# Fetching token rows by index in place of one-hot products in a two-layer mixture-of-experts kernel

**Profiler page.** The page is one execution under the profiler, slowest core; times in us unless marked ns, Lnnn a source line. Parts: engine busy times, 40 slices in busy tenths (PEclk is TensorE's granted clock), DMA queues, the critical chain, the costliest instruction groups (busy, mean ns, idle before and its releaser), DMA issues.

```text
span 960.2 us, 11406 instructions
## 1 busy us (share of the span) xinstructions
PE 907.5 (95%) x4536; PEld 541.5 (56%) x4536; DVE 275.1 (29%) x735; ACT 181.0 (19%) x406; POOL 89.8 (9%) x77
## 2 busy tenths in 40 slices
PE   6999999998999999999899999999989999999993
PEld 5988858997474434444343776855644444434431
DVE  2455513456151111111111402433431111211114
ACT  2332121213021111111011112553201111101001
POOL 0020504542020000000000400000110000000001
PEclk9999999999999999999999999999999999999997
DMA  9933342002666979999999862202999799999981
GB/s 331 379 120 146 99 165 89 1 1 95 256 236 231 383 264 347 386 396 392 396 393 395 300 209 99 73 17 88 382 368 379 273 359 372 392 397 392 396 313 45
DMA packets 107801, 248.51 MB, mean 259 GB/s; under 512 B 4904, under 2 KB 5488, under 8 KB 107760
## 3 DMA queue, kind: packets, MB, share of 16 engines
q1 hardware_dynamic: 102768, 241.18, 68.1%
q0 software_dynamic: 1456, 5.26, 1.5%
q10 hardware_dynamic: 3536, 1.50, 0.6%
HBM read 246.87 MB, written 1.06 MB: 258 GB/s over the span
## 4 chain that ended last, share of the span: by engine, by line
PE 80%; DMA 11%; DVE 3%; SPq 3%; issue 2%; POOL 1%; ACT 0%; POOLq 0%; PEldq 0%; DVEq 0%
PE bank L824 19%; PE bank L550 15%; DMA ring<-in_moe_w_up 9%; PE bank L856 8%; PE bank L806 5%; PE bank L865 4%; PE bank L559 4%; PE bank L1035 3%; PE bank L762 3%; SPq L435 3%; PE bank L702 2%; PE bank L685 2%; PE bank L696 2%; PE bank L530 2%; PE bank L1023 1%
## 5 line engine op out<-in xcount | busy, mean ns | idle before, releaser
L824 PE MATMUL bank<-ring,arena 128*64 128x512 f32 x960 | 215.2, 602 | 13.4 <-DMA ring<-in_moe_w_up 13.4
L1081 ACT ACTIVATE arena<-bank 128x512 f32<-128x512 f32 (+4 forms) x148 | 72.6, 498 | 547.3 <-PE bank L824 232.6
L824 PEld LDWEIGHTS bank<-ring,arena 128*64 128x64 f32 x960 | 70.8, 138 | 147.6 <-issue 146.1
L550 PE MATMUL bank<-xT,ring 128*128 128x256 f32 x640 | 146.1, 385 | 1.6 <-DMA ring<-in_a_w_in 1.2
L550 PEld LDWEIGHTS bank<-xT,ring 128*128 128x128 f32 x640 | 120.8, 192 | 18.6 <-issue 1.5
L856 PE MATMUL bank<-ring,arena 128*64 128x512 f32 x448 | 101.7, 596 | 2.0 <-DVE arena L1710 2.0
L1864 POOL TENSOR_TENSOR xN<-xN,arena 128x512 f32<-128x512 f32 x14 | 19.9, 1434 | 589.0 <-DVE xN L1549 589.0
L1710 DVE COPY arena<-bank 64x512 f32<-64x512 f32 x32 | 22.2, 694 | 175.0 <-PE bank L856 175.0
L806 PEld LDWEIGHTS bank<-arena,xN 128*128 128x128 f32 x512 | 60.5, 192 | 8.3 <-issue 5.7
L856 PEld LDWEIGHTS bank<-ring,arena 128*64 128x64 f32 x448 | 31.2, 137 | 59.8 <-issue 56.0
L806 PE MATMUL bank<-arena,xN 128*128 128x128 f32 x512 | 62.5, 276 | 1.4 <-ACT arena L1081 1.4
(11 more groups left out here) (193 smaller groups left out, 830.9 us busy)
## 6 DMA issues: line engine op xcount, KB each, us to landing
ring<-in_moe_w_gate SPq DMA_DIRECT2D x30, 2048.0 KB, 15.0
ring<-in_moe_w_up SPq DMA_DIRECT2D x30, 2048.0 KB, 16.1
ring<-in_moe_w_down SPq DMA_DIRECT2D x28, 2048.0 KB, 17.3
ring<-in_a_w_in SPq DMA_DIRECT2D x8, 2048.0 KB, 21.1
ring<-in_b_w_kv SPq DMA_DIRECT2D x4, 2048.0 KB, 21.6
ring<-in_a_w_out SPq DMA_DIRECT2D x2, 2048.0 KB, 8.4
arena<-in_moe_w_gate SPq DMA_DIRECT2D x2, 2048.0 KB, 9.0
arena<-in_moe_w_up SPq DMA_DIRECT2D x2, 2048.0 KB, 15.8
```

Source lines behind the costliest of these rows:

```text
L550: last = pe.matmul(ps(name, i)[:, 0:T], slot(n)[:, kc, ct * P:(ct + 1) * P], xT[:, kc, :], start=kc == 0, stop=kc == KC - 1)
L824: last = pe.matmul(GU[par][64 * half:64 * half + 64, :], xeT[:, kc, par * CAP:(par + 1) * CAP], w[:, :, kc, 256 * half:256 * half + 256], ...
L1081: return act.activation(out_, in_, f, **kw)
```

**Starting point.**

| | us |
|---|---|
| median of three runs | 964.09 |
| profiled execution, span | 960.2 |
| TensorE matmul busy | 907.5 (95%) |
| weight loads into TensorE busy | 541.5 (56%) |
| VectorE busy | 275.1 (29%) |
| ScalarE busy | 181.0 (19%) |
| GpSimd busy | 89.8 (9%) |

**Task.**

```python
def grouped_moe(x, router_w, router_b, w_gate, w_up, w_down):
    ...                                  # softmax router, best group, two experts, weights in gate[b, t, e]
    y = jnp.zeros_like(x)
    for e in range(N_EXPERTS):
        h = jax.nn.silu(x @ w_gate[e]) * (x @ w_up[e])
        y = y + gate[..., e:e + 1] * (h @ w_down[e])
    return y

def reference(x, ...):
    for l in range(DEPTH):
        h = gated_deltanet_mixer(...) if l < N_A_LAYERS else diff_attention_mixer(...)
        x = layer_norm(DN_ALPHA * x + h, ln_w[l, 0], ln_b[l, 0])
        y = grouped_moe(x, router_w, router_b, moe_w_gate[l], moe_w_up[l], moe_w_down[l])
        x = layer_norm(DN_ALPHA * x + y, ln_w[l, 1], ln_b[l, 1])
    return x
```

**Modification.**

- For all pairs but the first, the gathered rows come from DRAM: GpSimd stores xN to a DRAM tensor (xrows, two stores of 512 KB per layer), and for each pair starts an indirect DMA that fetches 128 rows of 4 KB into xg; TensorE turns them with eight transposes.
- The indices and gates of all slots come from table products on TensorE, run once per layer after the first gate and up products, which read the one-hot matrices of all experts (Pall, made by two VectorE instructions). Four small VectorE copies take them from PSUM.
- The scatter matrix is built already turned (GT), by one VectorE comparison with a row of all token numbers, so that its transposes go. Slots with no token get index 0 and gate 0.
- xg lies where lnp lies, so that the loads of the norm rows are issued after the last gather.

```diff
+                def slot_tables():
+                    pe.wait_ge(s["P_built"], 2)
+                    for pair in range(NE // 2):
+                        for tt in range(TT):
+                            last = pe.matmul(XG[:, 17 * pair:17 * pair + 17],
+                                             Pall[:, tt, 2 * pair:2 * pair + 2, :].rearrange("p a b -> p (a b)"),
+                                             gate[:, tt, 0:NE + 1], start=tt == 0, stop=tt == TT - 1)
+                    last.then_inc(s["idx_done"], 1)
-                def tokens(half, to=XG):
+                def tokens(half):
                     for kc in range(4 * half, 4 * half + 4):
-                        for tt in range(TT):
-                            last = pe.matmul(to[:, (kc % 4) * P:(kc % 4 + 1) * P], xN[:, tt, kc * P:(kc + 1) * P],
-                                             Pb[:, tt, :], start=tt == 0, stop=tt == TT - 1)
+                        last = pe.transpose(XG[:, (kc % 4) * P:(kc % 4 + 1) * P], xg[:, kc * P:(kc + 1) * P], ident)
                     last.then_inc(s["gathered"], 1)
...
@@ turn_hidden
-                    if par == 1:
-                        pe.wait_ge(s["G_built"], pair + 1)
-                        for tt in range(TT):
-                            last = pe.transpose(GU[1][:, 256 + tt * P:256 + (tt + 1) * P], G2[:, tt, :], ident)
...
@@ scatter
+                    pe.wait_ge(s["G_built"], pair + 1)
...
-                        last = pe.matmul(Y[i][:, :], hTG[:, 1, 256 + tt * P:256 + (tt + 1) * P], ys[:, c * 512:(c + 1) * 512],
+                        last = pe.matmul(Y[i][:, :], GT[:, tt * P:(tt + 1) * P], ys[:, c * 512:(c + 1) * 512],
...
@@ two_experts, TensorE
                     if not last:
-                        pe.wait_ge(s["P_built"], pair + 2)
+                        if first:
+                            pe.wait_ge(s["idx_ready"], 1)
+                        pe.wait_ge(s["rows_ready"], 16 * pair + 16)
                         tokens(0)
...
                 gate_up(0, 0, base, 0)
+                slot_tables()
...
@@ VectorE
+                def take_tables():
+                    dve.wait_ge(s["idx_done"], 1)
+                    dve.tensor_copy(idx32[:, :], XG[:, NE:NE + 17 * (NE // 2):17])
+                    dve.tensor_copy(slot_tok, XG[:, NE:NE + 17 * (NE // 2):17])
+                    dve.tensor_copy(slot_gate[0:CAP, :], XG[0:CAP, 0:19 * (NE // 2):19])
+                    step(dve.tensor_copy(slot_gate[CAP:P, :], XG[CAP:P, 1:1 + 19 * (NE // 2):19]))
+                    dve.sem_inc(s["idx_ready"], 1)
+                def scatter_matrix(pair):
+                    dve.tensor_scalar(GT, every_tok, slot_tok[:, bass.ds(pair, 1)], slot_gate[:, bass.ds(pair, 1)],
+                                      ALU.is_equal, ALU.mult).then_inc(s["G_built"], 1)
...
+                slots_of(0, 2)
+                slots_of(2, NE)
                 dve.wait_ge(s["gathered"], 2)
                 dve.tensor_copy(xeT[:, 4:8, :], YD[:, :].rearrange("p (a b) -> p a b", a=4)).then_inc(s["xe_ready"], 1)
                 route_passes(layer)
-                build_gather(1)
                 hidden(0, 0)
+                take_tables()
...
@@ GpSimd
+            def token_rows(layer):
+                s = moe_sems[layer]
+                for tt in range(TT):
+                    pool.wait_ge(Sm["x_ready"], 8 * layer + 2 * tt + 2)
+                    pool.dma_start(xrows[tt * P:(tt + 1) * P, :], xN[:, tt, :]).then_inc(st_rows, 16)
+                pool.wait_ge(st_rows, 16 * TT * (layer + 1))
+                pool.wait_ge(s["idx_ready"], 1)
+                for pair in range(1, NE // 2):
+                    if pair > 1:
+                        pool.wait_ge(s["gathered"], 2 * pair)
+                    pool.indirect_dma_start(xg, None, xrows, bass.IndirectOffsetOnAxis(ap=idx32[:, pair:pair + 1], axis=0))\
+                        .then_inc(s["rows_ready"], 16)
+                pool.wait_ge(s["gathered"], NE)
...
             layer_norm(0, lnp)
-            pool.wait_ge(Sm["x_ready"], 4)
+            token_rows(0)
             load_lnp(lnp, 0, 1)
             layer_norm(1, lnp)
```

More of the change, by code:

```diff
@@ L55 @@
 C_BEFORE = C_W4 + GRP
-C_COLS = C_BEFORE + GRP * GRP
+C_TOK = C_BEFORE + GRP * GRP
+C_COLS = C_TOK + TT
+C_EVERY = C_COLS
+C_ALL = C_EVERY + T
 def constants():
@@ L62, in constants @@
     r, c = i[:, None], i[None, :]
-    out = np.zeros((P, C_COLS), np.float32)
+    out = np.zeros((P, C_ALL), np.float32)
     def put(k, m):
@@ L81, in constants @@
     j = np.arange(GRP)
-    out[:, C_BEFORE:C_COLS] = (j[:, None] > j[None, :]).reshape(-1)
+    out[:, C_BEFORE:C_TOK] = (j[:, None] > j[None, :]).reshape(-1)
+    out[:, C_TOK:C_COLS] = i[:, None] + P * np.arange(TT)
+    out[:, C_EVERY:C_ALL] = np.arange(T)
     return out
@@ L125, in build @@
         w4 = cst[:, C_W4:C_W4 + GRP]
-        before = cst[:, C_BEFORE:C_COLS].rearrange("p (a b) -> p a b", a=GRP)
+        before = cst[:, C_BEFORE:C_TOK].rearrange("p (a b) -> p a b", a=GRP)
+        tok_ids = cst[:, C_TOK:C_COLS]
+        every_tok = cst[:, (C_LEV + 2) * P:(C_LEV + 2) * P + T]
+        idx32 = sb("idx32", [P, NE // 2], I32)
+        xrows = nc.dram_tensor("xrows", [T, D], F32, kind="Internal").ap()
         taken = [0]
@@ L190, in build @@
         hN = view(1536, 2, 256)
-        hTG = view(2048, 2, 512)
+        hT = view(2048, 2, 256)
+        GT = view(2560, T)
+        hTo = view(2048, 512)
         ys = view(3072, D)
+        Pall = view(2304, TT, NE, CAP)
         Pb = view(4096, TT, 2 * CAP)
         G2 = view(4352, TT, P)
+        xg = view(5120, D)
         RK = view(4608, TT, NE * PASSES + 2)
@@ L197, in build @@
         rt = view(4800, 320)
+        slot_tok = rt[:, 256:256 + NE // 2]
+        slot_gate = rt[:, 264:264 + NE // 2]
         rtw = view(3072, 256)
@@ L348, in build @@
         ld_lnr, ld_id, ld_gates = sem("ld_lnr"), sem("ld_id"), sem("ld_gates")
+        ld_every, st_rows = sem("ld_every"), sem("st_rows")
         ld_own_gu, ld_own_down, ld_spare = sem("ld_own_gu"), sem("ld_own_down"), sem("ld_spare")
@@ L356, in build @@
         Sm = {n: sem(n) for n in names}
-        moe_sems = [{n: sem(f"moe{layer}_{n}") for n in """P_built G_built gathered xe_ready gu_done sg_ready h_ready ht_done
+        moe_sems = [{n: sem(f"moe{layer}_{n}") for n in """P_built G_built idx_done idx_ready rows_ready gathered xe_ready gu_done sg_ready h_ready ht_done
             ht_ready down_done ys_ready scattered o_P o_gathered o_xe o_loaded o_gu o_sg o_h o_ht o_htr o_down o_ys
@@ L800, in weights, with first_tokens @@
                     pe.wait_ge(ring_loaded[n % RING], loads(n) + 16 * pair)
-                def tokens(half, to=XG):
+                def first_tokens(half, to):
                     for kc in range(4 * half, 4 * half + 4):
@@ L806, in tokens @@
                             last = pe.matmul(to[:, (kc % 4) * P:(kc % 4 + 1) * P], xN[:, tt, kc * P:(kc + 1) * P],
-                                             Pb[:, tt, :], start=tt == 0, stop=tt == TT - 1)
+                                             Pall[:, tt, 0:2, :].rearrange("p a b -> p (a b)"), start=tt == 0, stop=tt == TT - 1)
+                    last.then_inc(s["gathered"], 1)
+                def slot_tables():
[7 more added lines that the diff above has]
+                def tokens(half):
+                    for kc in range(4 * half, 4 * half + 4):
+                        last = pe.transpose(XG[:, (kc % 4) * P:(kc % 4 + 1) * P], xg[:, kc * P:(kc + 1) * P], ident)
                     last.then_inc(s["gathered"], 1)
@@ L852, in down @@
                     for fc in range(4):
-                        lhs = hTG[:, par, (fc % 2) * P + (fc // 2) * CAP:(fc % 2) * P + (fc // 2) * CAP + CAP]
+                        lhs = hT[:, par, (fc % 2) * P + (fc // 2) * CAP:(fc % 2) * P + (fc // 2) * CAP + CAP]
                         w = dn[:, fc, :] if not spare else oN[:, fc, :] if fc < 2 else xTh[:, fc - 2, :]
@@ L893, in experts @@
                 pe.wait_ge(Sm["x_ready"], 8 * layer + 4)
-                tokens(0)
-                tokens(1, to=YD)
+                first_tokens(0, XG)
+                first_tokens(1, YD)
                 residual(f"y{layer}", (3,), alone=True)
                 gate_up(0, 0, base, 0)
+                slot_tables()
                 wait_emptied(pe, f"rk{layer}")
@@ L939, in overflow @@
                             for fc in range(4):
-                                lhs = hTG[:, 0, (fc % 2) * P + (fc // 2) * CAP:(fc % 2) * P + (fc // 2) * CAP + CAP]
+                                lhs = hTo[:, (fc % 2) * P + (fc // 2) * CAP:(fc % 2) * P + (fc // 2) * CAP + CAP]
                                 for n in range(2):
@@ L947, in overflow @@
                                 tt, n = i // 2, i % 2
-                                last = pe.matmul(Y[i][:, :], hTG[0:CAP, 0, 256 + tt * P:256 + (tt + 1) * P],
```

(32 more changed lines are left out.)

**Predicted.** Weight transfers on saturated DMA engines, not TensorE, were taken to bound the expert stages. Per layer 6.7 (fetches) + 2.7 (norm rows) - 2 (small gaps) - 2 (earlier stall end) gave 5.4 us, about 11 in all: 975 us, range 960 to 985.

**Effect.** The kernel now needs 1.4% more time.

The changed kernel takes 978.42 us (976.71 to 979.84), against 964.61 us for the kernel before (961.38 to 966.20): a ratio of 1.0145 with a 95% interval of 1.0124 to 1.0166, 13.8 us slower. Both are medians of four runs; the 964.09 us given for the kernel before further up is the median of the first three of its four. The forecast was 975 us with a range of 960 to 985.

What follows compares the result with a forecast made beforehand.

Steps and rivals of the forecast that it cites:

- The weights set the end, not TensorE: Expert stages: weight transfers set the end; DMA is saturated once under way, share 1.05 at 394 GB/s in 420:440.
- TensorE loses 2.5 us per pair and pays 3.7 us per layer for the tables: Expert stages: TensorE saves 2.5 us for each of seven pairs, against about 3.7 us of table products per layer.
- Five of a layer's seven fetches count, 6.7 us: Expert stages: fetches take 1.33 us each; two of seven fall into slack, five add 6.7 us per layer.
- The norm rows cost 2.7 us per layer: End of gathers: 1.05 MB of norm parameters move from idle DMA into the saturated stretch, plus 2.7 us.
- The stores of the token rows cost nothing: Before layer 0's experts: 1.05 MB of row stores meet a DMA share of 0.12 in 290:300, counted as nothing.
- The sum, 5.4 us per layer: Per layer: 6.7 + 2.7 - 2 = 7.4, less 2 allowed for a stall ending earlier: 5.4 us.
- The 4 us of relief: Per layer: 2 us from later small gaps vanishing and 2 us allowed for the large stall ending earlier.
- small gaps: Expert stages: some 2 us of DMA slack outside the large stalls, expected to vanish, minus 2 us per layer.
- early slack: Early in stages: late ring-slot release drops DMA share to 0.32 and 0.28, about 7 us lost each; ends hardly sooner.
- The way to the other side: Rival: released slots remove both large stalls while added bytes fill other gaps, near 955 us; chance of faster 0.16.
- The 14 us: Rival's gain: some 14 us given back if released slots remove both large stalls.

**Why the prediction was right, and where its sizes were off.**

The change fetches token rows of seven of eight expert pairs by index and turns them with transposes, instead of gathering them with one-hot products; it made the kernel 13.8 us slower (978.42 us against 964.61), and 11 us had been forecast. **The main cause is the added traffic on DMA engines that the weight loads already saturate.** Each layer fetches seven times 0.52 MB and moves its 1.05 MB of norm rows from idle time into the weight stream. Given to the kernel before with no other change, plain loads of the fetches' size and the late norm rows cost 14.8 us (977.84 us against 963.05). With the fetches left out of the changed kernel and its norm rows issued early, it is level with the kernel before (964.54 us, ratio 0.9996, 0.9976 to 1.0016). Late in a stage, where the transfers set the pace, a pair of experts takes 31.92 us before, 33.21 us with one fetch beside it, 33.20 us with one plain load of the same size and 34.48 us with two fetches.

- *The weights set the end, not TensorE.* Right. TensorE shows 95% busy before the change, yet with the fetches taken away and its new order kept the kernel is no faster than before (968.16 us with the norm rows late, 964.54 us with them early). Some of the relief does arrive: without the fetches the products of the last pair but one start 1.7 and 3.9 us sooner after a stage's start than in the kernel before. That is what arrives of some 16.7 us less work per layer (seven pairs at 2.9 us, less 3.7 us for the table products). The norm rows and the lower clock of the last products take that back. In the trace the pairs that TensorE paces follow each other at 28.9 us before (730.73, 759.60) and at 25.95 us after (742.67, 768.62); where the transfers pace them, it is 31.9 us before (472.69, 504.61) and 33.2 us after (445.45, 478.66). The Trainium skill, Perfetto Trace Analysis, Identifying the Most-Contended Engine, calls matmul busy time a poor measure of how close a kernel is to TensorE's roofline. No run here measures that distance; what this case shows is that at 95% busy a relief of 16.7 us per layer brought 1.7 and 3.9 us.
- *TensorE loses 2.5 us per pair and pays 3.7 us per layer for the tables.* Right in kind. The eight transposes take 0.88 us in the chain, not the 1.8 us estimated as their most, and the gather products they replace 3.57 us, so that with the scatter matrix's transposes a pair loses 2.9 us; the tables take 3.68 us. Early in a stage the DMA engines run slack, because TensorE releases slots of the weight ring late. This slack was forecast to end hardly sooner, and the load that ends it is issued 58.6 us after the stage's start, against 58.9 before.
- *Five of a layer's seven fetches count, 6.7 us.* Right. Leaving all fetches out brings the last pair but one forward by 5.2 and 6.6 us and shortens the stages by 6.2 and 7.1 us; making twelve of them twice adds 13.5 us in all. One fetch adds 1.29 us to a pair that the transfers pace, where 1.33 us were forecast.
- *The norm rows cost 2.7 us per layer.* Right for where they lie: the last pair, beside which they land, takes 34.48 us instead of 31.92, 2.6 us more. But issued earlier they give back only 3.7 us over both layers in the timed runs, 3.2 and 1.5 us in the stages, because part of their price is then paid earlier in the stage.
- *The stores of the token rows cost nothing.* Borne out: the kernel of 964.54 us still has them.
- *The sum, 5.4 us per layer.* It holds up to the last gate and up products: they start 6.1 and 5.2 us later after the stage's beginning. In those the fetches take 5.2 and 6.6 us, the norm rows 2.6 us each, and the relief of TensorE gives back 1.7 and 3.9 us, where 6.7, 2.7 and 4 us had been forecast. It failed in two sizes. The 4 us of relief, 2 for small gaps and 2 for the early slack ending sooner, came in layer 1 but were 1.7 us in layer 0; that slack ended 0.3 to 0.4 us sooner, as the forecast's own reasoning (hardly sooner) had it. And TensorE's clock was left out altogether: the forecast looked at what a faster TensorE would finish, not at what it would do while waiting. Its waits for weights grew from 7.5 to 21.5 us in layer 0, the granted clock fell from 1.00 to 0.50, the lower of its two levels (1.2 GHz), at the end of the 5.6 us wait for the last weights and stood there until 518 us, and the last expert's gate and up products took 9.61 and 9.26 us, against 8.79 and 7.09 us before. That is 0.8 and 2.2 us on the end of the stages, so that they grew by 6.7 and 7.2 us. The same happened with the added transfers alone on the kernel before (9.31 and 8.44 us), so that it needs nothing of the new order. Twelve products whose result nothing reads, ahead of them, brought both to 7.09 us; the whole kernel then took 976.55 us, too little a difference for its interval.
- *The way to the other side, ring slots released earlier so that the early slack vanishes, near 955 us.* (The 14 us named for it would give 950 us.) The slack did shrink, from DMA shares of 0.32 and 0.28 to 0.74 and 0.71 in the worst windows. But the load that ends it is issued only 0.3 to 0.4 us sooner. It is filled in part by the added transfers and in part by the weights themselves, also in the kernel without fetches: 50 to 60 us into a stage 118 GB/s were moved in both layers before, 217 and 186 in the changed kernel without its fetches, and 270 and 267 with them. What the new order gains by itself is the 1.7 and 3.9 us above, not 7 us per layer. No run has the new order without any of the added bytes; with the fetches out and the norm rows early the kernel was level with the one before.

The Trainium skill, DMA: Bandwidth & Descriptors, Issuing engines are not separate DMA queues, says that transfers run on the same 16 DMA engines and interleave, whichever engine issues them. The trace agrees: with GpSimd's fetches beside them, SyncE's gate loads take a median of 17.7 us to land against 15.0 before, at the same 394 GB/s in sum. The Trainium skill, TensorE: Matmul & The Clock Gate, HAM oscillation, describes waits for data after which products start at the lower clock; the 9.61 us above, beside 7.02 us at the full clock, agree.

Left open: the clock's worth over the whole kernel, and some 2.4 us by which the two profiled executions differ before the first expert stage. In the six experiments' traces the first gate and up products start 0.5 to 3.2 us later than the 290.14 us of the kernel before, 1.1 us later in the one that has none of the change's edits there; it looks like the spread of single executions, which no run was made to test.

**What to carry to other kernels.**

Before moving work from an engine to the DMA queues, look at the DMA share in the stretch where it will run, not over the span: at a share of 1.04 an added fetch of 0.52 MB cost 1.29 us, and its size over 394 GB/s is 1.33 us, however busy the relieved engine looked. Count what the change displaces as well: a buffer laid over another moved a load of 1 MB out of idle time into the saturated stretch, and moving it back to an earlier place regained 3.7 us over both layers. Where a faster engine will only wait longer, price the lower clock at which it starts again.

**What the runs showed of the hardware.**

A fetch of 128 indexed rows of 4 KB costs the bandwidth of a plain load of the same size: a pair paced by the transfers takes 33.21 us beside one and 33.20 us beside the other. The fetch occupies GpSimd for 0.95 us, the plain load for 0.54 us, and the medians to landing are 7.5 and 6.9 us. Twelve more fetches lengthened the kernel by 13.5 us, 1.1 us each, as some of them found slack.

The 32 records of the table products leave TensorE without a gap, and yet in layer 0 the granted clock of the window behind them was 0.83: it fell as they ended, stood at 0.50 in 304 to 306 us and was back at 1.00 from 307 us. The gate and up products that follow took 8.71 us there, against 7.02 us for those ahead of the tables, and 8.4 to 9.9 us in the five experiments that have the tables. In layer 1 of the changed kernel the windows beside the tables show 1.00, in two of the experiments 0.86 and 0.83. The clock fell in layer 0 while the engine's records show no idle time; what lets it fall was not tried.
